# Feed-forward chunks taken in pairs in a two-layer decoder step: one down-projection for two chunks, and the convolution state turned once a layer

### What is the reference?

```python
D_MODEL, SEQ, DEPTH, DEC_BATCH, D_FF = 1024, 1024, 2, 8, 2816
def conv_ffn(h, prev, w_up, conv_w, conv_b, w_down):
    up = h @ w_up
    a, b = up[..., :D_FF], up[..., D_FF:]
    ext = jnp.concatenate([prev, a], axis=1)          # prev: 2 rows of state per sampled sequence
    c = conv1d_depthwise(ext, conv_w) + conv_b        # 3 taps along the tokens
    return (jax.nn.silu(c) * b) @ w_down, ext[:, -2:]
```

### What was edited?

Chunks are taken two at a time. TensorE does up b of chunk 2i, up a of 2i+1, up b of 2i+1, up a of 2i+2, and then one down-projection for both chunks: each of its eight groups is 18 matmuls into the same PSUM banks (9 with the weights of chunk 2i, 9 with those of 2i+1), and its result is added once. The last two chunks keep single down-projections. The weight units are loaded and split in the new order, six to a pass of the loop. The second chunk's gate goes to the buffers that only the last chunk used.

The convolution state of all 22 chunks is loaded at once by 8 DMAs into the place of a table that the attention has used, turned by three transposes into one bank, copied to SBUF by ScalarE, and VectorE copies each chunk's 16 columns from there.

```diff
-                def state_rows(c):
-                    pe.wait_ge(sc_in, (l * FC + c + 1) * 16)
-                    pe.wait_ge(bank_free[6], T6_FFN[l] + c)
-                    pe.matmul(bank[:, 6, 0:16], conv_st[:, :], ident[0:16, 0:16], start=True, stop=True
-                              ).then_inc(bank_full[6], 1)
+                def turn_conv_state():
+                    b = claim(pe, ("cst", l), 6)
+                    pe.wait_ge(sc_in, (l + 1) * 16 * KC)
+                    for g in range(NT):
+                        rows = min(P, 16 * FC - g * P)
+                        ins = pe.transpose(bank[:, b, g * P:g * P + rows], conv_raw[0:rows, g, :],
+                                           ident[0:rows, 0:rows])
+                    ins.then_inc(bank_full[b], 1)
...
-                def down(c, n, i, first_use):
-
-                    pe.wait_ge(g_lo_done, l * FC + c + 1)
-                    unit_ready(l, n, i * 3)
+                def down_part(u, n, m, hi, lo, begins, ends):
+                    for n_, (w, x) in enumerate(((w_hi, hi), (w_hi, lo), (w_lo, hi))):
+                        for t in range(NT):
+                            ins = pe.matmul(grp(u[0])[:, t, :], w_of(w, l, n, m), x[:, cols(t)],
+                                            start=(begins and n_ == 0), stop=(ends and n_ == 2))
+                    return ins
+
+                def down_two(i):
+
                     for m in range(KC):
-                        u = ffn_use(l, c, first_use + m)
+                        u = ffn_use(l, i, 4 + m)
+                        if m == 0:
+                            pe.wait_ge(g_lo_done, l * FC + 2 * i + 1)
+                            unit_ready(l, U_FFN + 5, i * 6)
                         wait_group(u)
...
+                        down_part(u, U_FFN + 5, m, gate_hi, gate_lo, True, False)
+                        if m == 0:
+                            pe.wait_ge(g_lo_done, l * FC + 2 * i + 2)
+                            unit_ready(l, U_FFN + 6, i * 6)
+                        down_part(u, U_FFN + 6, m, last_hi, last_lo, False, True).then_inc(fg_full[u[0]], 1)
...
-                def chunk(c, i):
...
+                def two_chunks(i):
...
+                        new_rows(2 * i)
+                        up_unit(ffn_use(l, i, 1), U_FFN + 2, i)
+                    up_unit(ffn_use(l, i, 2), U_FFN + 3, i)
+                    new_rows(2 * i + 1)
+                    up_unit(ffn_use(l, i, 3), U_FFN + 4, i)
+                    down_two(i)
...
-                def chunk(i):
-                    gate_b(i, ffn_use(l, i, 0))
-                    low_gate(i, gate_hi, gate_lo)
-                    dve.wait_ge(bank_full[7], T7_FFN[l] + i + 1)
-                    take_a(i + 1, ffn_use(l, i, 1))
-
-                with dve.Fori(0, FC - 2) as i:
-                    chunk(i)
-                    add_rows(i, 2, range(KC))
-                    taps(i + 1)
...
+                with dve.Fori(0, FP - 1) as i:
+                    gate_b(2 * i, ffn_use(l, i, 0))
+                    low_gate(2 * i, gate_hi, gate_lo)
+                    take_a(2 * i + 1, ffn_use(l, i, 1))
+                    taps(2 * i + 1)
+                    gate_b(2 * i + 1, ffn_use(l, i, 2))
+                    low_gate(2 * i + 1, last_hi, last_lo)
+                    take_a(2 * i + 2, ffn_use(l, i, 3))
+                    add_rows(i, 4, range(2))
+                    taps(2 * i + 2)
+                    add_rows(i, 4, range(2, KC))
```

More of the change, by code:

```diff
@@ L38 @@
 QT_N = SEQ // P
+FP = FC // 2
+assert FC == 2 * FP
 T_ORDER = (0, 2, 1)
@@ L196, in hybrid_decoder_kernel @@
         v_dup = sb("v_dup", [8, P])
-        conv_st = sb("conv_st", [16, P])
         parts_b = sb("parts_b", [P, P])
@@ L256, in hybrid_decoder_kernel @@
         lam_in = over("lam_in", [P, 4, P], CON_AT + 4 * CON["sin"][0])
+        conv_raw = over("conv_raw", [P, NT, P], CON_AT + 4 * CON["sin"][0])
+        conv_st = area(7264, 16 * FC)
         x_buf = [area(1024 * t, 1024) for t in range(QT_N + 1)]
@@ L377, in flat, with end_use @@
             return bank[:, b:b + 2, :].rearrange("p a b -> p (a b)")
-        F_USES = 2 + 10 * (FC - 1) + 1 + NT * PAIRS - 1
+        F_USES = 1 + 12 * (FP - 1) + 3 + KC + NT * PAIRS
         assert F_USES % 2 == 0
         def ffn_use(l, i, j):
-            return (1 + j) % 2, l * (F_USES // 2) + (1 + j) // 2 + i * 5
+            return (1 + j) % 2, l * (F_USES // 2) + (1 + j) // 2 + i * 6
+        def end_use(l, i, j):
+            return ffn_use(l, FP - 1, 3 + KC + i * PAIRS + j)
         def f_full(eng, u):
@@ L402, in tiles @@
             return ap.rearrange("p (a b) -> p a b", a=NT)
-        T6_FFN, T7_FFN = [0] * DEPTH, [0] * DEPTH
+        T7_FFN = [0] * DEPTH
         def raw_of(l, n):
@@ L429, in unit_used @@
             elif n == U_LAYER - 3:
-                f_full(eng, ffn_use(l, FC - 2, 2))
+                f_full(eng, ffn_use(l, FP - 1, 2))
             elif n == U_LAYER - 2:
-                f_full(eng, ffn_use(l, FC - 2, 2 + KC))
+                f_full(eng, ffn_use(l, FP - 1, 2 + KC))
             elif n == U_LAYER - 1:
-                f_full(eng, ffn_use(l, FC - 1, NT * PAIRS))
+                f_full(eng, end_use(l, NT - 1, PAIRS - 1))
             else:
@@ L888, in _ @@
                 ni = 2 * l + 1
-                T6_FFN[l], T7_FFN[l] = USES[6] + NT, USES[7] + NT
+                T7_FFN[l] = USES[7] + NT
                 def wait_group(u, i=0):
@@ L907, in up_unit @@
                 def up_unit(u, n, i=0, between=None):
-                    unit_ready(l, n, i * 3)
+                    unit_ready(l, n, i * 6)
                     wait_group(u)
@@ L941, in down @@
-                        ins.then_inc(fg_full[u[0]], 1)
-                def chunk(c, i):
-                    if isinstance(c, int):
-                        up_unit(ffn_use(l, c, 1), U_FFN + 2, i, last_spread)
-                        new_rows(c)
-                    else:
[L949 to L952, removed]
+                        down_part(u, U_FFN + 5, m, gate_hi, gate_lo, True, False)
@@ new lines, in down_two, with down_one @@
+                        if m == 0:
+                            pe.wait_ge(g_lo_done, l * FC + 2 * i + 2)
+                            unit_ready(l, U_FFN + 6, i * 6)
+                        down_part(u, U_FFN + 6, m, last_hi, last_lo, False, True).then_inc(fg_full[u[0]], 1)
+                def down_one(n):
+                    pe.wait_ge(g_lo_done, l * FC + FC - 1)
+                    unit_ready(l, n)
+                    for m in range(KC):
+                        u = ffn_use(l, FP - 1, 3 + m)
+                        wait_group(u)
+                        down_part(u, n, m, gate_hi, gate_lo, True, True).then_inc(fg_full[u[0]], 1)
@@ new lines, in two_chunks @@
+                def two_chunks(i):
+                    if isinstance(i, int):
+                        up_unit(ffn_use(l, i, 1), U_FFN + 2, i, last_spread)
+                        new_rows(2 * i)
+                    else:
+                        new_rows(2 * i)
+                        up_unit(ffn_use(l, i, 1), U_FFN + 2, i)
[3 more added lines that the diff above has]
+                    down_two(i)
@@ L954, in last_spread @@
                 def last_spread():
-                    state_rows(0)
+                    turn_conv_state()
                     spread(ni, NT - 1)
-                    assert (USES[6], USES[7]) == (T6_FFN[l], T7_FFN[l])
+                    assert USES[7] == T7_FFN[l]
                 spread(ni, 1)
-                chunk(0, 0)
-                with pe.Fori(1, FC - 2) as i:
+                two_chunks(0)
+                with pe.Fori(1, FP - 1) as i:
                     up_unit(ffn_use(l, i, 0), U_FFN + 1, i)
-                    chunk(i, i)
@@ L965, in _ @@
-                up_unit(ffn_use(l, FC - 2, 0), U_LAYER - 5)
-                up_unit(ffn_use(l, FC - 2, 1), U_LAYER - 4)
+                    two_chunks(i)
+                up_unit(ffn_use(l, FP - 1, 0), U_LAYER - 5)
                 new_rows(FC - 2)
-                state_rows(FC - 1)
-                up_unit(ffn_use(l, FC - 2, 2), U_LAYER - 3)
+                up_unit(ffn_use(l, FP - 1, 1), U_LAYER - 4)
+                up_unit(ffn_use(l, FP - 1, 2), U_LAYER - 3)
                 new_rows(FC - 1)
-                down(FC - 2, U_LAYER - 2, 0, 3)
@@ L972, in _ @@
-                USES[6] += FC
+                down_one(U_LAYER - 2)
                 USES[7] += FC
@@ L982, in turn_tokens @@
                     for j in (PAIRS - 2, PAIRS - 1):
-                        f_freed(pe, ffn_use(l, FC - 1, 1 + i * PAIRS + j))
+                        f_freed(pe, end_use(l, i, j))
                     if t in (1, 2):
@@ L996, in _ @@
                     for j in range(PAIRS):
-                        u = ffn_use(l, FC - 1, 1 + i * PAIRS + j)
+                        u = end_use(l, i, j)
                         wait_group(u)
@@ L1049, in raw_taken @@
```

(109 more changed lines are left out.)

### Where does the old version spend its time?

The page is one execution under the profiler, slowest core; times in us unless marked ns, Lnnn a source line. Parts: engine busy times, 40 slices in busy tenths (PEclk is TensorE's granted clock), DMA queues, the critical chain, the costliest instruction groups (busy, mean ns, idle before and its releaser), DMA issues.

```text
span 2544.9 us, 41025 instructions
## 1 busy us (share of the span) xinstructions
PE 2468.6 (97%) x16420; PEld 2328.4 (91%) x16420; DVE 1415.4 (56%) x1901; ACT 715.6 (28%) x1362; POOL 804.0 (32%) x544
## 2 busy tenths in 40 slices
PE   8999989999999999999999999999999999999997
PEld 7988879899999999999898887889999999999996
DVE  7666664654445544455576666547444554445535
ACT  4244442421211112112244444333121121211112
POOL 2277663122221222211125666622222112121122
PEclk9999999999999999999999999999999999999998
DMA  4355553011101111012124556411110111111111
GB/s 160 117 183 188 183 196 107 20 57 50 42 33 50 50 50 42 33 50 71 42 63 159 180 184 206 137 59 51 50 42 33 50 50 50 38 37 50 50 34 67
DMA packets 79186, 210.76 MB, mean 83 GB/s; under 512 B 9370, under 2 KB 30642, under 8 KB 78816
## 3 DMA queue, kind: packets, MB, share of 16 engines
q1 hardware_dynamic: 58448, 141.03, 16.8%
q0 software_dynamic: 18496, 67.58, 8.0%
q10 hardware_dynamic: 2144, 0.79, 0.1%
HBM read 181.35 MB, written 20.01 MB: 79 GB/s over the span
## 4 chain that ended last, share of the span: by engine, by line
PE 79%; DVE 7%; POOL 6%; issue 4%; ACT 2%; DMA 1%; ACTq 0%; DVEq 0%; SPq 0%; POOLq 0%
PE bank L915 36%; PE bank L939 20%; PE bank L552 7%; PE bank L567 5%; POOL arena L1346 3%; POOL arena L1338 2%; PE bank L626 1%; POOL w_lo L1300 1%; PE bank L651 1%; DVE arena L2000 1%; DVE act_lo L1992 1%; PE bank L730 1%; PE bank L707 1%; PE bank L1002 1%; PE bank L640 1%
## 5 line engine op out<-in xcount | busy, mean ns | idle before, releaser
L1425 POOL TENSOR_TENSOR w_lo<-w_raw,w_hi 128x1024 fp32r<-128x1024 f32 x126 | 310.3, 2463 | 1160.2 <-ACT w_hi L1801 1160.2
L2386 DVE TENSOR_TENSOR resid<-bank,resid 128x1032 f32<-128x1032 f32 x336 | 414.0, 1233 | 95.4 <-PE bank L939 95.4
L915 PE MATMUL bank<-act_hi,w_hi 128*128 128x344 f32 x2016 | 433.0, 323 | 0.0
L915 PE MATMUL bank<-act_hi,w_lo 128*128 128x344 f32 x2016 | 426.3, 320 | 0.0
L915 PE MATMUL bank<-act_lo,w_hi 128*128 128x344 f32 x2016 | 425.6, 319 | 0.0
L915 PEld LDWEIGHTS bank<-act_hi,w_lo 128*128 128x128 f32 x2016 | 339.6, 188 | 0.0
L915 PEld LDWEIGHTS bank<-act_hi,w_hi 128*128 128x128 f32 x2016 | 335.0, 188 | 4.6
L915 PEld LDWEIGHTS bank<-act_lo,w_hi 128*128 128x128 f32 x2016 | 337.0, 188 | 0.0
L939 PE MATMUL bank<-gate_hi,w_hi 128*128 128x344 f32 x1008 | 238.7, 345 | 10.6 <-DVE arena L2376 5.6
L552 PE MATMUL bank<-act_hi,w_hi 128*128 128x344 f32 x672 | 224.2, 334 | 0.2 <-ACT arena L1653 0.2
L552 PE MATMUL bank<-act_hi,w_lo 128*128 128x344 f32 x672 | 222.1, 330 | 0.0
(11 more groups left out here) (248 smaller groups left out, 4077.7 us busy)
## 6 DMA issues: line engine op xcount, KB each, us to landing
w_raw<-in_w_up SPq DMA_DIRECT2D x88, 512.0 KB, 3.6
w_raw<-in_w_down SPq DMA_DIRECT2D x44, 512.0 KB, 3.5
w_raw<-in_w_in SPq DMA_DIRECT2D x32, 512.0 KB, 4.3
out<-arena SPq DMA_DIRECT2D x22, 512.0 KB, 3.6
arena<-arena SPq DMA_DIRECT2D x64, 129.0 KB, 2.4
w_raw<-in_w_out SPq DMA_DIRECT2D x16, 448.0 KB, 4.3
mix_spill<-arena SPq DMA_DIRECT2D x12, 516.0 KB, 3.2
arena<-in_x_prompt SPq DMA_DIRECT2D x8, 512.0 KB, 10.0
```

Of the source, the lines that this page charges most:

```text
L915: ins = pe.matmul(grp(u[0])[:, t, :], w_of(w, l, n, k), x[:, k, cols(t)], start=(k == 0 and n_ == 0), stop=(k == KC - 1 and n_ == 2))
L1425: pool.tensor_tensor(w_lo[:, slot, :], w_raw[:, r % SLOTS, 0:1024], w_hi[:, slot, :].bitcast(F32), ALU.subtract).then_inc(w_lo_done, 1)
L2386: dve.tensor_tensor(tiles(resid[:, m, :]), grp(u[0]), tiles(resid[:, m, :]), ALU.add).then_inc(fg_free[u[0]], 1)
```

### How fast was the old version?

| what | before |
|---|---|
| time, median of 3 runs | 2548.26 us (2547.46 to 2549.95) |
| span of the profiled execution | 2544.9 us |
| TensorE matmuls (PE) busy | 2468.6 us (97%), 16420 instructions |
| weight loads (PEld) busy | 2328.4 us (91%) |
| VectorE (DVE) busy | 1415.4 us (56%) |
| ScalarE (ACT) busy | 715.6 us (28%) |
| GpSimd (POOL) busy | 804.0 us (32%) |
| share of the chain of waits: L915 (up), L939 (down) | 36%, 20% |
| residual adds, L2386, DVE | 336 of 1233 ns, 414.0 us |

### What happened to the run time?

The edit saved 2.5% of the run time.

The kernel after took 2484.1 us (median of 4 runs, 2481.48 to 2485.9) where the kernel before took 2547.87 us in the same session: a ratio of 0.9746, 95% interval 0.9734 to 0.9758. That is 63.8 us less. I had forecast 2498 us, 50 us less, and a range whose lower end was 2489 us: the direction was right, the gain was 14 us larger than the sum and 5 us outside the range.

The account below looks back on a forecast made before the run. In the feed-forward stages TensorE's matmuls were taken to set the pace, 35.4 us a chunk. Savings of 38 us (down-projections) and 14 (state matmuls), less 2 for transposes and copy, made 50 us off: 2498 us, between 2489 and 2513.

Parts of the forecast that it names:

- the sum: Whole kernel: 38 us from down-projections plus 14 from state matmuls minus 2 for transposes and copy, 50 us off.
- The down-projections, 38 us forecast: Feed-forward stages: joining 20 paired chunks a layer removes the whole 0.94 us excess per down-projection, 2 x 20 x 0.94.
- The doubt behind the upper end of the range: Down-projections: half of the 0.94 us stays as a fixed cost of a matmul group, giving 2513 us.
- The state's matmuls, 14 us forecast: Feed-forward chain: 44 small matmuls turning the convolution state, 0.32 us each and all on the chain, go away.
- "About 1 us each layer" for the three transposes: State handling: three transposes a layer and the copy behind them cost about 1 us each layer.
- The way to the other side: Joint down-projections: TensorE stands for two weight splits, 7 us, in 20 passes; 140 us lost, about 2638 us; slower 0.04.

### Why was the prediction right in direction and 14 us too high?

**Main cause.** The kernel became 63.8 us faster (2547.87 to 2484.1), and about 35 of these come from joining the down-projections, because a group of PSUM banks is then filled for 2.83 us between two adds of 1.23 us instead of 1.42. Before, a bank set's round trip, nine matmuls, an add and two handovers, took about 3.0 us where two groups of matmuls need 2.84, so TensorE waited; it also waited 0.2 us a chunk for VectorE's copy of up a. After, nothing waits there. In the middle of a stage two chunks took 70.88 us before, 70.04 in the old kernel with the new state handling alone, and 68.28 in the new kernel: the last step, 1.76 us in each of 20 pairs, is the 35 us. (Joining with the old state handling was not run.)

With the adds of the old kernel shortened by a third, and nothing else changed, the kernel fell from 2548.4 (the old kernel in that session) to 2524.6 us and each down-projection by 0.56 us: the adds' duration sat on TensorE's path. In 40 chunks that is 22 of the 35 us. The other 13 lie in the first two groups of each down-projection, around the copy of up a; they are read from the traces, and no run took them alone. With VectorE's reading of PSUM raised again in the new kernel, by 4.4 us a pair but out of the way of the other steps, the kernel took 2481.5 us: it is not VectorE's lighter load that helped.

**The down-projections, 38 us forecast: nearly right, at 35.** I had put down the whole difference between a down-projection and an up-projection, 0.94 us by the chain, to the waits for VectorE. These all went, but 0.10 of the 0.94 belonged to the state's matmul ahead. The doubt behind the upper end of the range, that half of it was a fixed cost of a group, was unfounded: with shorter adds all groups but the first two took about 1.41 us, the time of their nine matmuls.

**The state's matmuls, 14 us forecast: gone, but wrong as a part by itself.** Each cost 0.42 us and not the 0.32 I had read from the chain, so the 40 in the pairs gave about 17 us, where 13 of the 14 had been forecast. That the middle of the stages came out so near the sum, 52 us for the 50 forecast there, is partly luck: 3 us too much in one term and 4 too little in the other. With the new state handling put alone into the old kernel, though, the time fell only from 2548.4 to 2539.8 us, since the copy of 16 columns from SBUF waited behind GpSimd and lengthened the wait for the last gate of each layer from 2.8 to 5.5 us. In the new kernel 40 of these 42 copies took 0.16 us, and no wait for the last gate's banks is left.

**"About 1 us each layer" for the three transposes: not seen.** The transposes take TensorE 0.30 us, no more than the state's matmul that stood in their place, and ScalarE's copy (0.45 us) runs beside an up-projection; the start of the stage grew shorter, not longer.

**The step that failed: the sum held no term for a gain at the start and the end of each layer.** I priced the middle of the stage and let the ends go with 2 us of cost and the 0.32 us of four state matmuls, 0.7 us lost in all. They gave 11.2 us: 2.5 us at each start, 2.7 and 3.5 us at the ends. At the start, the first down-projection had waited 1.9 us for its gate and then run 1.4 us longer at half the clock; now three up-projections come first. At the end, the diff also turns the next-to-last chunk's new rows (a small transpose on TensorE, whose result ScalarE stores) one up-projection earlier, which I had not priced: ScalarE had stood 16.8 us behind that turn before it came to the gate, and the last gate freed its banks 2.7 us late. With this one line put back into the new kernel it took 2492.75 us, 8.6 us more. That the two ends together are better by only 6.2 us between the old kernel and the new one fits the new copy behind GpSimd, which makes the old order worse in the new kernel. The gain at the start comes with the new order of chunks, by the traces: with the new state handling alone the start took 1.4 us longer in layer 0 and as long as before in layer 1. No run changed the start by itself.

**The way to the other side, a wait for the weights: did not come.** I had put a loss of 140 us on TensorE standing for two weight splits in each pass. TensorE waited for a split weight unit twice in the whole run, 0.7 us each, once a layer at the start.

### What carries over to other kernels?

Where two PSUM sets alternate, compare the whole round trip of one set (its matmuls, the handover, the engine that empties it, the handover back) with the time for two sets' matmuls; if it is longer, accumulate more into a set before it is emptied. Once the trip is the shorter one, expect nothing from a lighter load on the emptying engine. Price the first and the last turn of a loop apart from its middle: waits hidden in the middle stand bare there, and a wait of two microseconds can cost the clock as well, as the 1.9 us did here in both layers. A step moved from PSUM to SBUF has a new neighbour, and one run of that part alone shows it.

### What did the runs show of the hardware that I had not expected?

VectorE's copy of 16 columns between two places in SBUF took 0.16 us when GpSimd was idle and 2.37 us when it ran into a weight split of GpSimd (2.49 us), with which it ended; in the old kernel with the new state handling alone none of 42 escaped it (2.346 us at least). The low part of a gate, which reads two SBUF operands, shows that the order decides: in the kernel before it began about 1.0 us ahead of a split 42 times out of 44 and took 1.23 us; in the kernel after it begins 0.9 us behind the start of a split 40 times out of 44, ends 1.1 us behind the split's end and takes 2.58 us. The adds, which read one operand from PSUM, kept 1.23 us throughout, also the 42 of the new kernel's 176 that ran beside a split. The Trainium skill's page "SBUF — State Buffer", section "Who interferes with whom", says that a VectorE copy, or an instruction with two SBUF inputs, can contend with GpSimd for ports, and that whoever starts first holds them for its whole instruction; the durations here agree.

Behind a TensorE wait of 1.9 us the granted clock averaged 0.73 over the next 6 us, behind one of 2.7 us 0.70, and behind two of 4.7 us, in the new kernel with the one line put back, 0.70 and 0.55. Where it fell the matmuls came 0.287 us apart instead of 0.158. Behind a wait of 2.8 us it stayed at 1.00, in the new kernel and, at the end of layer 1, in the old one, although the same wait in layer 0 had cost it. What set these cases apart these runs don't show.
